# Memory K and V computed token-major, with 512-wide moving weights, in a two-layer decoder step on eight Trainium2 cores

## Chip, cores and metric

One Trainium2 chip, eight cores, one program. Each core handles 256 prompt tokens, a halo of 144 in front of them and 8 sample tokens; the memory projections are computed in full on every core. The metric is the device time in microseconds of the slowest core.

## What is computed

The part of the reference that the change touches is the memory K and V of both layers, from 256 memory tokens of 1024 features:

```python
def memory_kv(mem, g, w, k_gain):
    B, M, _ = mem.shape
    k, v = jnp.split(rms_norm(mem, g) @ w, [MEM_W], axis=-1)      # w: 1024 x 512, K 256 wide, V 256 wide
    k = rms_norm(k.reshape(B, M, MEM_HEADS, HEAD_DIM), k_gain)    # 4 heads of 64
    return k, v.reshape(B, M, MEM_HEADS, HEAD_DIM)
```

`rms_norm(x, g)` is x * rsqrt(mean(x^2) + 1e-6) * g. Behind it come layer A (projections `au` pooling branch, `ag` gates, `aq` memory queries, `am` memory gates, attention to the memory, output `ao`) and layer B (`bk`, `bv`, `bq`, `bqm`, `bg`, `bm`, `bo`) with sliding-window attention and memory attention.

## The kernel before

Weights come in slabs of 512 KB (1024 features by 128 outputs for all projections), 61 in all and in the order of `P` in `STEPS` (lines 105 to 159). `STEPS` is an order written out by hand: every engine walks through it and does its own part of each step. Arithmetic is fp32 with two-part fp32r operands: every operand is split into a high part (a ScalarE copy that rounds to fp32r) and a rest (VectorE subtracts the high part from the original), and a product is three matmuls (`PASSES`: high x high, rest x high, high x rest). `project` (516) does a slab as 8 feature chunks x 3 passes = 24 matmuls, the slab's 128x128 blocks stationary and the tokens moving: 256 columns for memory, 392 or 408 in layer A, 264 in layer B.

A slab's way: SyncE loads it to one of four raw buffers (`load_slab`, 438; it waits until the rest of four slabs earlier is done), ScalarE makes the high part in one of three split buffers (`high`, 727; it waits until TensorE is done with the slab three earlier), VectorE the rest (`rest`, 907). `high` and `rest` of a slab stand three `P` steps ahead of its use.

Memory slabs are `m0k0` to `m1v1` (lines 107 to 114): per layer two slabs of K and two of V. The memory tokens are split once for each layer, with the layer's norm weight applied in the split (`memory_high`, 737, `memory_rest`, 917). ScalarE squares all of memory in one instruction (845), VectorE adds the halves (`add_halves`, 1101, 1120), GpSimd adds on to one chunk (`chunk_sums`, 1263), TensorE sums over partitions (`SM mem`), VectorE and GpSimd make the factors (`variances`, `rsqrt`), TensorE spreads them over rows (`RB rmem`). A K slab goes through `head` (743, squares and a scaled copy on ScalarE), `HS` (sums over each head on TensorE, root on GpSimd), `HX` and `HN`; a V slab is scaled by VectorE and transposed (`TV`). `KW` steps are matmuls on ones with no use for the result.

Then come `XA` (split of x for layer A, 891), `SQ` (squares of x on ScalarE, 893; at `SQ 1` VectorE adds the two halves and GpSimd sums further), `P aq0`, `P aq1`, `SX x` (the sums of x on TensorE) and `P au0`. On ScalarE, a `P` step of a query or K slab calls `head(name)`, which first waits for the slab's matmuls (745). A step's parts on one engine run strictly in the order of `STEPS`; engines meet at semaphores. `Z`, `S`, `T`, `V`, `H` are rings of PSUM banks, with a full and a free semaphore.

## Time and profile before

| | |
|---|---|
| time, median of 2 runs | 317.29 us (317.23 to 317.36) |
| the profiled execution | 317.58 us |
| its span, slowest core (7) | 315.8 us |
| spans of the cores | 313.2 to 315.8 us |
| TensorE, matmul | 304.1 us busy, 96% of the span |
| VectorE | 191.4 us, 61% |
| ScalarE | 157.2 us, 50% |
| GpSimd | 102.7 us, 33% |
| HBM read, written | 37.65 MB, 2.75 MB |

The span runs from the first to the last instruction of a core; the time of the execution has a little around it. A matmul's record lasts longer than its share of a stream, since successive ones overlap; the chain of waits counts a stream from one start to the next. The granted clock is 1.00 at 2.4 GHz and 0.50 at 1.2 GHz. In the rows below PE is TensorE, DVE VectorE, ACT ScalarE, POOL GpSimd; a row reads start, duration, engine, line, operation, output<-inputs, shapes, count, and in square brackets the idle time of the engine ahead of it with what ended it.

### The profile page before, as it was taken

The numbers are of one execution on the slowest core, as the hardware profiler recorded it, in microseconds if no ns is written. First come the engines' busy times: TensorE is split into PE (matmuls) and PEld (weight loads), VectorE is DVE, ScalarE is ACT, GpSimd is POOL, SyncE is SP. The second block draws the span as 40 slices with busy tenths as digits, with TensorE's granted clock in tenths as the row PEclk, the third lists the DMA queues.
The fourth block names the chain that finished last, engine by engine and source line by source line (L and its number), as shares of the span: only waits on it lengthen the run. The fifth ranks groups of instructions, "written<-read, shape, count | busy, mean of one in ns | idle before, by whom it ended". The sixth has DMA issues, their size and how long they took to land.

```text
span 315.8 us, 5500 instructions; the slowest of 8 cores (313.2 to 315.8 us)
## 1 busy us (share of the span) xinstructions
PE 304.1 (96%) x2106; PEld 282.8 (90%) x2106; DVE 191.4 (61%) x362; ACT 157.2 (50%) x313; POOL 102.7 (33%) x101
## 2 busy tenths in 40 slices
PE   6589999999999999999999999999999999999996
PEld 5589999999889997879999999998888888897996
DVE  0666976266655678565555548746576568674561
ACT  1793983336533233433544452547646667774420
POOL 0043026422664892000221235035962552230000
PEclk9687999999999999999999999999999999999999
DMA  6997559310851242322443332344224224233392
GB/s 79 308 316 262 147 197 304 129 66 2 235 181 68 66 136 84 116 68 66 133 136 101 108 126 66 119 149 130 72 68 134 68 66 129 73 97 109 92 258 66
DMA packets 14250, 40.51 MB, mean 128 GB/s; under 512 B 2920, under 2 KB 4720, under 8 KB 14224
## 3 DMA queue, kind: packets, MB, share of 16 engines
q1 hardware_dynamic: 14224, 40.15, 41.4%
q8 instruction: 17, 0.28, 0.4%
q14 instruction: 9, 0.07, 0.1%
HBM read 37.65 MB, written 2.75 MB: 128 GB/s over the span
## 4 chain that ended last, share of the span: by engine, by line
PE 87%; ACT 3%; DVE 3%; DMA 3%; SPq 2%; POOL 2%; issue 1%; ACTq 0%; DVEq 0%; POOLq 0%
PE ps_z L535 62%; PE ps_s L624 4%; PE ps_v L671 4%; PE ps_t L641 3%; PE ps_t L563 3%; DMA tables_sb<-tables 3%; PE ps_z L683 3%; PE ps_t L567 2%; ACT split_a_sb L735 1%; SPq L448 1%; PE ps_h L535 1%; PE ps_h L575 1%; PE ps_s L616 1%; PE ps_v L546 1%; DVE pool_area_sb L1077 1%
## 5 line engine op out<-in xcount | busy, mean ns | idle before, releaser
L535 PE MATMUL ps_z<-split_a_sb,slabs_sb 128*128 128x392 f32 (+3 forms) x744 | 129.4, 333 | 6.6 <-DVE slabs_sb L1115 5.6
L535 PEld LDWEIGHTS ps_z<-split_a_sb,slabs_sb 128*128 128x128 f32 x744 | 122.3, 197 | 10.3 <-DVE slabs_sb L1115 5.8
L535 PE MATMUL ps_z<-split_b_sb,slabs_sb 128*128 128x264 f32 (+2 forms) x672 | 97.5, 303 | 0.0
L535 PEld LDWEIGHTS ps_z<-split_b_sb,slabs_sb 128*128 128x128 f32 x672 | 93.5, 189 | 2.8 <-issue 2.3
L910 DVE TENSOR_TENSOR slabs_sb<-raw_sb,slabs_sb 128x1024 fp32r<-128x1024 f32 x59 | 78.4, 1328 | 26.8 <-ACT slabs_sb L732 26.4
L732 ACT ACTIVATE slabs_sb<-raw_sb 128x1024 fp32r<-128x1024 f32 x59 | 62.1, 1052 | 8.1 <-PE ps_z L535 6.8
L1235 POOL TENSOR_TENSOR attn_sb<-attn_sb,inv_sb 128x1024 f32<-128x1024 f32 (+2 forms) x14 | 23.6, 1688 | 41.2 <-DVE inv_sb L1049 41.2
L759 ACT ACTIVATE turned_sb<-gate_sb 128x392 f32<-128x392 f32 (+1 forms) x16 | 7.6, 478 | 30.2 <-DVE gate_sb L956 30.2
L1024 DVE TENSOR_REDUCE top_sb<-ps_s 128x4 f32<-128x1024 f32 x11 | 13.5, 1225 | 9.6 <-PE ps_s L624 9.6
L735 ACT ACTIVATE split_a_sb<-x_sb,tables_sb 128x408 fp32r<-128x408 f32 (+1 forms) x16 | 9.4, 628 | 19.0 <-DVE x_sb L1099 19.0
L832 ACT ACTIVATE attn_t_sb<-ps_t 128x1024 f32<-128x1024 f32 x11 | 11.2, 1022 | 14.8 <-PE ps_t L641 14.8
L816 ACT ACTIVATE attn_sb<-ps_s,low_sb,rq_b_sb 128x256 f32<-128x256 f32 x32 | 17.6, 557 | 1.9 <-DVE low_sb L1030 1.9
L1206 POOL TENSOR_TENSOR rq_b_sb<-rq_b_sb,power_sb 128x6 f32<-128x6 f32 x8 | 10.6, 1326 | 23.8 <-DVE rq_b_sb L976 23.8
L1252 POOL TENSOR_TENSOR pool_area_sb<-pool_area_sb 128x423 f32<-128x423 f32 (+3 forms) x16 | 17.9, 1122 | 0.8
L1099 DVE TENSOR_TENSOR x_sb<-ps_z,x_sb 128x392 f32<-128x392 f32 (+1 forms) x15 | 7.6, 504 | 11.3 <-PE ps_z L535 11.3
L750 ACT ACTIVATE head_sq_sb<-ps_z 128x264 f32<-128x264 f32 (+2 forms) x16 | 6.6, 414 | 14.9 <-PE ps_z L535 14.9
L1206 POOL TENSOR_TENSOR head_r_sb<-head_r_sb,power_sb 128x4 f32<-128x4 f32 (+1 forms) x6 | 7.5, 1246 | 20.1 <-DVE head_r_sb L976 20.1
L956 DVE SCALAR_TENSOR_TENSOR gate_sb<-ps_z,rstd_sb 128x392 f32<-128x392 f32 (+1 forms) x16 | 8.0, 497 | 8.8 <-PE ps_z L535 8.5
L563 PEld LDWEIGHTS ps_t<-tables_sb,head_sq_sb 128*128 128x128 f32 x96 | 12.0, 191 | 0.0
L641 PE MATMUL ps_t<-tables_sb,attn_sb 128*128 128x128 f32 x88 | 11.9, 279 | 0.0
L563 PE MATMUL ps_t<-tables_sb,head_sq_sb 128*128 128x2 f32 x96 | 11.9, 240 | 0.0
L1277 POOL TENSOR_TENSOR sum_x_sb<-attn_sb 128x392 f32<-128x392 f32 x1 | 1.0, 1029 | 32.1 <-ACT attn_sb L765 32.1
(160 smaller groups left out, 337.3 us busy)
## 6 DMA issues: line engine op xcount, KB each, us to landing
raw_sb<-w SPq DMA_DIRECT2D x59, 512.0 KB, 3.4
x_sb<-x SPq DMA_DIRECT2D x2, 816.0 KB, 9.8
y<-x_sb SPq DMA_DIRECT2D x8, 132.0 KB
gate_sb<-memx SPq DMA_DIRECT2D x4, 256.0 KB, 7.8
mixw_sb<-mix SPq DMA_DIRECT2D x1, 896.0 KB, 7.0
raw_sb<-w SPq DMA_DIRECT2D x2, 256.0 KB, 8.6
km_s_sb<-mem_ks SPq DMA_DIRECT2D x1, 512.0 KB, 6.2
vm_s_sb<-mem_vs SPq DMA_DIRECT2D x1, 512.0 KB, 7.0
```

The lines of the kernel that those rows point to most:

```text
L535: last = mm(bank[:, 0:n], slabs[:, s % SPLIT_SLOTS, ws, kc, :], src[:, xs, kc, col:col + n], start=(i == 0 and ws + xs == 0), stop=(i == K ...
L563: last = mm(ps_t[:, 1, 2 * j:2 * j + 2], head_sq[:, slot, at:at + P], head_sel, start=True, stop=True, skip_group_check=True)
L624: last = mm(ps_s[:, par, c * 256:(c + 1) * 256], w["q"][ROWS[par], w["c0"] + c, cols], keys, start=w["mem"] is not None, stop=True, skip_g ...
L641: last = tr(ps_t[:, kc, e * P:(e + 1) * P], attn[:, i, e, kc * P:(kc + 1) * P], ident)
L671: last = mm(ps_v[ROWS[par], c * P:(c + 1) * P], vals, attn_t[:, i, kc, par * 2 + c, :], start=(kc == 0), stop=(kc == 1), skip_group_check= ...
L732: f(slabs[:, s % SPLIT_SLOTS, 0], raw[:, s % RAW_SLOTS], ACT.Copy).then_inc(high_in, 1)
L816: last = f(attn[:, i, e, :], ps_s[:, e // 2, (e % 2) * 256:(e % 2 + 1) * 256], ACT.Exp, bias=low[:, i, e:e + 1], scale=unit_factors(name)[ ...
L910: ve.tensor_tensor(slabs[:, s % SPLIT_SLOTS, 1], raw[:, s % RAW_SLOTS], slabs[:, s % SPLIT_SLOTS, 0].bitcast(F32), ALU.subtract).then_inc( ...
L1024: own(ve.tensor_reduce(top[:, i, :], ps_s[:, :, :].rearrange("p r (c n) -> p (r c) n", c=2), AX.X, ALU.max))
L1206: return tt(a, a, power[:, 0:a.shape[1]], ALU.pow)
L1235: tt(p_, p_, r, ALU.mult).then_inc(attn_in, 1)
L1252: own(tt(dst[:, start:UW], src[:, start:UW], src[:, start - half:UW - half], ALU.add))
```

## The change

The memory tokens, without the norm weight, become the stationary operand (a chunk of 128 features by a tile of 128 tokens), and a layer's K and V weights side by side, 512 columns, the moving one. Slabs are now pairs of feature chunks, all 512 outputs wide: `m00` to `m03` for layer 0, `m10` to `m13` for layer 1; each is 2 chunks x 3 passes x 2 token tiles = 12 matmuls. Layer 0 is summed in the two banks of `ps_z`, layer 1 in the two of `ps_s`. The norm weight goes into the split of the weights (two instructions for a slab on ScalarE and on VectorE in place of one), and memory is split once for both layers.

The result has tokens on partitions. V is one scaled copy for each tile (`memory_values`). K: ScalarE squares it (`MS`, `key_square`), VectorE sums over each head (`key_sum`), adds the term with epsilon and scales K by the root, which GpSimd takes (`MF`: `key_factors`, `memory_keys`), four transposes bring it to feature-major (`MT`), and ScalarE copies it out with the gain (`key_rows`). The squares of memory are GpSimd's (two products of 1024 columns, then a sum of 1024 ahead of `chunk_sums`). `XA` is in four steps of two chunks, x is loaded in four parts, the first memory pair is loaded ahead of the tables. `SQ 0` and `SQ 1` stand behind `P aq0`, and `MF 1` behind them; `MT mk1` stands ahead of `SX x`. `RB rmem`, `KW 6`, `XM` and the memory slabs' `HS`, `HX`, `HN`, `TV` are gone. The diff's core:

```diff
-MEM0 = ["m0k0", "m0k1", "m0v0", "m0v1"]
-MEM1 = ["m1k0", "m1k1", "m1v0", "m1v1"]
+MEM = [f"m{layer}{pair}" for layer in range(2) for pair in range(4)]
...
-KW 14 | P m0k0
-P m0k1 | KW 6 | SM mem | HS m0k0 | XM 0 | HX m0k0
-P m0v0 | RB rmem | HS m0k1 | HN m0k0 | XM 1 | HX m0k1
-P m0v1 | TV m0v0 | HN m0k1 | XA 0
-P m1k0 | TV m0v1 | XA 1
-P m1k1 | HS m1k0 | HX m1k0 | SQ 0
-P m1v0 | HS m1k1 | HN m1k0 | HX m1k1 | SQ 1
-P m1v1 | TV m1v0 | HN m1k1
-P aq0 | TV m1v1
-P aq1 | SX x | HS aq0
+KW 14 | P m00
+P m01
+P m02
+P m03 | MS 0
+P m10 | SM mem | MF 0 | XA 0
+P m11 | XA 1
+P m12 | XA 2 | MT mk0
+P m13 | XA 3 | MS 1
+P aq0 | SQ 0 | SQ 1 | MF 1
+P aq1 | MT mk1 | SX x | HS aq0
 P au0 | RB rx | HS aq1 | HX aq0
...
+            def load_memory(q):
                 two = slice(2 * q, 2 * q + 2)
                 dma(memx[:, two], io["memx"][:, two]).then_inc(mem_in[q], 16)
-                if q < 2:
-                    dma(raw[:, 0, HALVES[q]], io["w"][0, :, HALVES[q]]).then_inc(first_in[q], 16)
-            load_slab(1)
+            load_memory(0)
+            dma(tables[:, 0:gains], io["tables"][:, 0:gains]).then_inc(gains_in, 16)
+            for h in range(2):
+                dma(raw[:, 0, HALVES[h]], io["w"][0, :, HALVES[h]]).then_inc(first_in[h], 16)
+            for q in range(1, 4):
+                load_memory(q)
+                load_slab(q)
             dma(tables[:, gains:early], io["tables"][:, gains:early]).then_inc(early_in, 16)
-            for s in range(2, 5):
+            for s in range(4, len(SLABS)):
                 load_slab(s)
-            dma(x[:, 0:4], io["x"][:, 0:4]).then_inc(x_in[0], 16)
-            load_slab(5)
-            dma(x[:, 4:8], io["x"][:, 4:8]).then_inc(x_in[1], 16)
-            for s in range(6, len(SLABS)):
-                load_slab(s)
+                if s < 8:
+                    two = slice(2 * s - 8, 2 * s - 6)
+                    dma(x[:, two], io["x"][:, two]).then_inc(x_in[s - 4], 16)
...
+            def project_memory(name):
+                s, layer, pair = SLAB[name], int(name[1]), int(name[2])
+                if s > 0:
+                    pe.wait_ge(low_in, s + 1)
+                for j in range(2):
+                    kc = 2 * pair + j
+                    if s == 0:
+                        pe.wait_ge(low_in if j else first_low, 1)
+                    if layer == 0:
+                        pe.wait_ge(xm_low, kc + 1)
+                    for ws, xs in PASSES:
+                        for tile in range(2):
+                            last = mm(memory_bank(layer, tile), x_m[:, xs, kc, tile * P:(tile + 1) * P],
+                                      slabs[:, s % SPLIT_SLOTS, ws, HALVES[j]].rearrange("p k n -> p (k n)"),
+                                      start=(kc == 0 and ws + xs == 0), stop=(kc == KC - 1 and xs == 1))
+                last.then_inc(mem_done, 1)
+            def key_transposes(name):
+                layer = int(name[2])
+                pe.wait_ge(keys_in, layer + 1)
+                T.wait_free(pe, name)
+                for c in range(2):
+                    for tile in range(2):
+                        last = tr(ps_t[:, 0, (2 * c + tile) * P:(2 * c + tile + 1) * P],
+                                  key_n[layer][:, (2 * tile + c) * P:(2 * tile + c + 1) * P], ident)
+                last.then_inc(T.full[0], 1)
...
+                    if name == AQ[0]:
+                        pe.wait_ge(keys_in, 1)
...
+                if name == UNITS[0]:
+                    pe.wait_ge(keys_in, 2)
...
-                f(slabs[:, s % SPLIT_SLOTS, 0], raw[:, s % RAW_SLOTS], ACT.Copy).then_inc(high_in, 1)
+                    slab_used(act, s - SPLIT_SLOTS)
+                if SLABS[s] in MEM:
+                    memory_weights_high(s, 0)
+                    memory_weights_high(s, 1).then_inc(high_in, 1)
+                else:
+                    f(slabs[:, s % SPLIT_SLOTS, 0], raw[:, s % RAW_SLOTS], ACT.Copy).then_inc(high_in, 1)
+            def memory_weights_high(s, j):
+                return f(slabs[:, s % SPLIT_SLOTS, 0, HALVES[j]], raw[:, s % RAW_SLOTS, HALVES[j]], ACT.Copy,
+                         scale=tb("gain_m")[:, 2 * s + j:2 * s + j + 1])
             def split_high(dst, src, gains, kc, signal):
                 f(dst[:, 0, kc, :], src, ACT.Copy, scale=gains[:, kc:kc + 1]).then_inc(signal, 1)
-            def memory_high(layer, kcs=range(KC)):
-                gains = tb("gain_m")[:, layer * KC:(layer + 1) * KC]
-                for kc in kcs:
-                    act.wait_ge(mem_in[kc // 2], 16)
-                    split_high((x_m0, x_m1)[layer], memx[:, kc, :], gains, kc, xm_high)
+            def memory_high(pair):
+                act.wait_ge(mem_in[pair], 16)
+                for kc in (2 * pair, 2 * pair + 1):
+                    f(x_m[:, 0, kc, :], memx[:, kc, :], ACT.Copy).then_inc(xm_high, 1)
+            def key_square(layer):
+                act.wait_ge(mem_done, 4 * layer + 4)
+                f(key_sq.rearrange("p (t n) -> p t n", t=2), memory_bank(layer)[:, :, 0:2 * P], ACT.Square).then_inc(key_squares, 1)
+            def memory_values(layer):
+                act.wait_ge(token_rstd, SS["mem"])
+                for tile in range(2):
+                    last = f(vm[:, layer, tile, :], memory_bank(layer, tile)[:, 2 * P:4 * P], ACT.Copy, scale=rstd_t[:, 0, tile:tile + 1])
+                last.then_inc(values_in, 1)
+            def key_rows(name):
+                layer = int(name[2])
+                T.wait_full(act, name)
+                f(km[:, layer].rearrange("p c n -> p (c n)"), ps_t[:, 0, :], ACT.Copy, scale=tb("head_mk")[:, layer:layer + 1])\
+                    .then_inc(T.free[0], 1)
...
-            for h, kcs in enumerate(HALVES):
-                memory_high(0, range(2 * h, 2 * h + 2))
+            memory_high(0)
+            for h in range(2):
                 act.wait_ge(first_in[h], 16)
-                f(slabs[:, 0, 0, kcs], raw[:, 0, kcs], ACT.Copy).then_inc(high_in if h else first_high, 1)
-            memory_high(0, range(4, 8))
-            high(1)
-            act.wait_ge(early_in, 16)
-            f(squares_m, memx, ACT.Square).then_inc(mem_squares, 1)
-            high(2)
+                memory_weights_high(0, h).then_inc(high_in if h else first_high, 1)
+            for s in range(1, 3):
+                memory_high(s)
+                high(s)
+            memory_high(3)
             coming = len(SLABS)
             for kind, name in STEPS:
-                if kind in ("SC", "P", "XM", "MX", "GB") and coming < len(SLABS):
+                if kind in ("SC", "P", "MX", "GB") and coming < len(SLABS):
                     high(coming)
...
+                elif kind == "MS":
+                    key_square(int(name))
+                elif kind == "MF":
+                    memory_values(int(name))
+                elif kind == "MT":
+                    key_rows(name)
...
-                elif kind == "XM":
-                    memory_high(1, range(4 * int(name), 4 * int(name) + 4))
                 elif kind == "XA":
-                    half = int(name)
-                    act.wait_ge(x_in[half], 16)
-                    Z.wait_full(act, MEM0[-1])
-                    for kc in range(4 * half, 4 * half + 4):
+                    act.wait_ge(x_in[int(name)], 16)
+                    for kc in (2 * int(name), 2 * int(name) + 1):
                         split_high(x_a, x[:, kc, :], tb("gain_a"), kc, xa_high)
                 elif kind == "SQ":
...
+                if SLABS[s] in MEM:
+                    memory_weights_rest(s, 0)
+                    memory_weights_rest(s, 1).then_inc(low_in, 1)
+                else:
+                    ve.tensor_tensor(slabs[:, s % SPLIT_SLOTS, 1], raw[:, s % RAW_SLOTS], slabs[:, s % SPLIT_SLOTS, 0].bitcast(F32),
+                                     ALU.subtract).then_inc(low_in, 1)
+            def memory_weights_rest(s, j):
+                return ve.scalar_tensor_tensor(slabs[:, s % SPLIT_SLOTS, 1, HALVES[j]], raw[:, s % RAW_SLOTS, HALVES[j]],
+                                               tb("gain_m")[:, 2 * s + j:2 * s + j + 1],
+                                               slabs[:, s % SPLIT_SLOTS, 0, HALVES[j]].bitcast(F32), ALU.mult, ALU.subtract)
             def split_rest(dst, src, gains, kc, signal):
                 ve.scalar_tensor_tensor(dst[:, 1, kc, :], src, gains[:, kc:kc + 1], dst[:, 0, kc, :].bitcast(F32),
                                         ALU.mult, ALU.subtract).then_inc(signal, 1)
-            def memory_rest(layer, kcs=range(KC)):
-                gains = tb("gain_m")[:, layer * KC:(layer + 1) * KC]
-                for kc in kcs:
-                    dve.wait_ge(xm_high, layer * KC + kc + 1)
-                    split_rest((x_m0, x_m1)[layer], memx[:, kc, :], gains, kc, xm_low)
+            def memory_rest(pair):
+                for kc in (2 * pair, 2 * pair + 1):
+                    dve.wait_ge(xm_high, kc + 1)
+                    ve.tensor_tensor(x_m[:, 1, kc, :], memx[:, kc, :], x_m[:, 0, kc, :].bitcast(F32), ALU.subtract).then_inc(xm_low, 1)
...
+            def key_sum(layer):
+                dve.wait_ge(key_squares, layer + 1)
+                own(ve.tensor_reduce(key_r[:, layer], key_sq.rearrange("p (t h d) -> p t h d", t=2, d=HD), AX.X, ALU.add))
+            def key_factors(layer):
+                own.wait()
+                dve.wait_ge(e2_in, 1)
+                ve.scalar_tensor_tensor(key_r[:, layer], key_r[:, layer], 1.0 / HD,
+                                        e2_t[:, 0, 0:2].rearrange("p (t h) -> p t h", h=1).to_broadcast([P, 2, 4]), ALU.mult, ALU.add)\
+                    .then_inc(key_sums, 1)
+            def memory_keys(layer):
+                dve.wait_ge(key_rstd, layer + 1)
+                dve.wait_ge(values_in, layer + 1)
+                ve.tensor_tensor(key_n[layer].rearrange("p (t h d) -> p t h d", t=2, d=HD),
+                                 memory_bank(layer)[:, :, 0:2 * P].rearrange("p t (h d) -> p t h d", d=HD),
+                                 key_r[:, layer].rearrange("p t (h d) -> p t h d", d=1).to_broadcast([P, 2, 4, HD]), ALU.mult)\
+                    .then_inc(keys_in, 1)
...
+                elif kind == "MS":
+                    key_sum(int(name))
+                elif kind == "MF":
+                    key_factors(int(name))
+                    memory_keys(int(name))
                 elif kind == "XA":
-                    for kc in range(4 * int(name), 4 * int(name) + 4):
...
-            pool.wait_ge(half_sums, 1)
-            chunk_sums(squares_m.rearrange("p k n -> p (k n)"), NMEM, sum_m)
+            squares_f = squares_m.rearrange("p k n -> p (k n)")
+            for half in range(2):
+                for pair in (2 * half, 2 * half + 1):
+                    pool.wait_ge(mem_in[pair], 16)
+                cols = slice(4 * half * NMEM, 4 * (half + 1) * NMEM)
+                own(tt(squares_f[:, cols], memx[:, 4 * half:4 * half + 4].rearrange("p k n -> p (k n)"),
+                       memx[:, 4 * half:4 * half + 4].rearrange("p k n -> p (k n)"), ALU.mult))
+            own.wait()
+            own(tt(squares_f[:, 0:4 * NMEM], squares_f[:, 0:4 * NMEM], squares_f[:, 4 * NMEM:], ALU.add))
+            own.wait()
+            chunk_sums(squares_f, NMEM, sum_m)
...
-                    pool.wait_ge(half_sums, 2)
+                    pool.wait_ge(half_sums, 1)
                     chunk_sums(attn_flat[0], NX, sum_x)
...
+                elif kind == "MF":
+                    pool.wait_ge(key_sums, int(name) + 1)
+                    rsqrt(key_r[:, int(name)].rearrange("p t h -> p (t h)")).then_inc(key_rstd, 1)
```

Elsewhere the diff puts the two layers' weights in the new order on the host, removes memory's cases from `width`, `moving`, `head_blocks`, `token_factors` and `head_norm`, lets `slab_used` and `GH` wait on `mem_done`, and lets the output of memory K and V wait on the new semaphores.

## Rows read from the trace of the kernel before

**Rows 1.** The spans and granted clocks of the cores.

```profile
core 5: 313.2 us, clock 0.989
...
core 7: 315.8 us, clock 0.984
```

**Rows 2.** The chain of waits, in order of time: start us, us, what.

```profile
29.01 2.88 PE ps_z L535 x24
...
50.65 4.28 PE ps_z L535 x24
...
54.92 1.01 PE ps_v L546 x10
```

**Rows 3.** TensorE's timeline, core 7: start us, us, instructions, idle time before them.

```profile
11.47 8.72 PE L535 MATMUL ps_z<-split_a_sb,slabs_sb 128*128 128x256 f32 x48 [5.64 <-DVE slabs_sb L1115]
...
22.64 0.61 PE L546 MATMUL ps_v<-ones_sb,head_w_sb 128*128 128x1 f32 x4 [1.12 <-POOL head_w_sb L1267]
...
45.90 4.53 PE L535 MATMUL ps_z<-split_a_sb,slabs_sb 128*128 128x392 f32 x24
...
56.69 4.68 PE L535 MATMUL ps_z<-split_a_sb,slabs_sb 128*128 128x408 f32 x24
```

**Rows 4.** TensorE's timeline on core 5.

```profile
43.38 4.53 PE L535 MATMUL ps_z<-split_a_sb,slabs_sb 128*128 128x392 f32 x24
```

**Rows 5.** TensorE's timeline at 230 us: wide bf16 matmuls, and eight transposes.

```profile
230.91 0.59 PE L616 MATMUL ps_s<-masks_sb,ident_sb 128*128 128x512 bf16 x2
...
232.50 1.09 PE L641 MATMUL ps_t<-tables_sb,attn_sb 128*128 128x128 f32 x8
```

**Rows 6.** Windows, TensorE: stretch, its length, busy, granted clock, DMA share, GB/s.

```profile
12.00:16.00 4.00, 4.00 (x21) 0.50 1.02 336
...
17.00:18.00 1.00, 1.00 (x8) 0.68 1.13 310
...
24.00:25.00 1.00, 1.00 (x9) 0.73 0.90 280
...
27.00:28.00 1.00, 1.00 (x7) 0.56 0.78 311
```

**Rows 7.** GpSimd's timeline: sums, roots, and one product of 1024 columns.

```profile
18.80 2.12 POOL L1265 TENSOR_TENSOR turned_sb<-turned_sb 128x512 f32<-128x512 f32 x1 [17.96 <-DVE turned_sb L1103]
...
23.73 0.71 POOL L1206 TENSOR_TENSOR rstd_t_sb<-rstd_t_sb,power_sb 128x2 f32<-128x2 f32 x1 [1.14 <-DVE e_t_sb L931]
...
47.49 2.86 POOL L1265 TENSOR_TENSOR attn_sb<-attn_sb 128x816 f32<-128x816 f32 x1 [2.17 <-DVE attn_sb L1103]
...
50.43 1.94 POOL L1267 TENSOR_TENSOR sum_x_sb<-attn_sb 128x408 f32<-128x408 f32 x1
...
63.36 1.64 POOL L1206 TENSOR_TENSOR rq_a_sb<-rq_a_sb,power_sb 128x8 f32<-128x8 f32 x1 [3.71 <-DVE rq_a_sb L976]
...
85.93 1.89 POOL L1235 TENSOR_TENSOR attn_sb<-attn_sb,inv_sb 128x1024 f32<-128x1024 f32 x1 [2.11 <-DVE inv_sb L1049]
```

**Rows 8.** VectorE's timeline: rests of slabs and of x, and a sum.

```profile
15.04 1.22 DVE L910 TENSOR_TENSOR slabs_sb<-raw_sb,slabs_sb 128x1024 fp32r<-128x1024 f32 x1 [0.56 <-ACT slabs_sb L732]
...
19.96 2.05 DVE L910 TENSOR_TENSOR slabs_sb<-raw_sb,slabs_sb 128x1024 fp32r<-128x1024 f32 x1 [0.17 <-ACT slabs_sb L732]
...
33.79 2.30 DVE L914 SCALAR_TENSOR_TENSOR split_a_sb<-x_sb,tables_sb,split_a_sb 128x408 fp32r<-128x408 f32 x4
...
45.56 1.85 DVE L1103 TENSOR_TENSOR attn_sb<-attn_sb,attn_t_sb 128x1632 f32<-128x1632 f32 x1
```

**Rows 9.** The page's slices (40 of 7.9 us): what the DMA engines moved.

```profile
GB/s 79 308 316 262 147 197 304 129 66 2 235 181 68 66 136 84 116 68 66 133 136 101 108 126 66 119 149 130 72 68 134 68 66 129 73 97 109 92 258 66
```

**Rows 10.** ScalarE's timeline: a square of x, and the head of `aq0`.

```profile
40.05 1.58 ACT L895 ACTIVATE attn_sb<-x_sb 128x1632 f32<-128x1632 f32 x1
...
50.47 0.50 ACT L750 ACTIVATE head_sq_sb<-ps_z 128x392 f32<-128x392 f32 x1 [3.22 <-PE ps_z L535]
...
51.33 0.39 ACT L777 ACTIVATE vm_sb<-ps_t 128x256 f32<-128x256 f32 x1
```

127 lines of the change are left out of this document (59 added, 68 removed).

## The prediction

> **What bounds the kernel now.** I read the cores first [rows 1]: the slowest, core 7, spans 315.8 us, the fastest 313.2. The page's busy line has TensorE far ahead of the others, so the question is where its gaps and its slow-clock time lie. The chain of waits shows it: up to 24 us there are hops through DMA, ScalarE, VectorE and GpSimd (the last are the sums of the memory squares, which GpSimd begins at 18.8 [rows 7]); from 50 us it is one TensorE piece after another, as in [rows 2], to the end. The timeline of TensorE [rows 3] gives two marks that I carry through: `aq0` starts at 45.90 and `au0` at 56.69. Is a saving ahead of `au0` passed on to the end? On core 5 `aq0` starts at 43.38 [rows 4], 2.5 us ahead of core 7, and its span is 2.6 us shorter: one for one. Behind `au0`'s start the change alters only which semaphores a few waits name. So the sum is: when does `au0` start, and at which clock. The profiled execution took 317.58 us in all (span 315.8), 0.3 above the median of 317.29; I add the change of the span to 317.3.
>
> **Removed and added on TensorE.** Before, a memory slab is 24 matmuls of 256 columns, 2.88 us in the chain [rows 2], 0.120 each; a slab of 392 is 4.28, or 0.178, so 0.43 ns per further column. After, a slab is 12 matmuls of 512. The trace has no such fp32r matmul. By the slope it takes 0.120 + 256 x 0.43 ns = 0.230; two bf16 ones of 512 columns end 0.59 after the first began, one alone being 0.38, so 0.21 apart [rows 5]. I take 0.22: 2.65 a slab, 21.2 for eight (20.2 to 22.1), against 8 x 2.88 = 23.0. Gone too are the head sums, widened rows and transposes of eight slabs, the `RB rmem` rows and six keep-warm matmuls. In their place come twice four transposes; eight take 1.09 or less [rows 5], so 0.5 for four. The Trainium skill (TensorE: Matmul & The Clock Gate, Back-to-back issue gap) gives columns / 2.4 GHz + 2.5 ns, 0.216 us here; by it eight slabs would be 20.7 us, 0.5 less than my sum. No row has that shape.
>
> **The front if TensorE alone sets it.** The first matmul comes at 11.47 now [rows 3]; the first memory pair is asked for ahead of the tables, 0.45 earlier: 11.0. From 12 to 16 the granted clock is 0.50, its lower level of 1.2 GHz, and its mean of 0.68 between 17 and 18 puts the rise at 17.6 [rows 6]; TensorE had been idle for 5.64 us [rows 3]. I keep those 6.2 us of work at half speed, 3.1 lost. Then 11.0 + 3.1 + 21.2 + 0.6 (four sums, `SM`) + 0.5 (`mk0`) = 36.4 for the start of `aq0`, 9.5 ahead of 45.90.
>
> **The front if VectorE sets it.** The squares of memory leave ScalarE and become GpSimd work: four instructions of 1024, 1024, 1024 and 512 columns and one of 256. GpSimd alone needs 1.89 for 1024 [rows 7]. But beside VectorE it took 2.12 for 512 and 2.86 for 816, and VectorE's slab rest, which is 1.22 alone [rows 8], took 2.05 during the first of these sums [rows 7, 8]. That is as if their two-input instructions took turns. The slabs stream at about 310 GB/s (the page's GB/s slices two and three [rows 9]), so the last memory pair, 2.66 MB into the queue, lands near 16.5. Behind it GpSimd has 2.0 + 2.1 + 1.1 + 0.6 = 5.8 and VectorE the rests of slabs 2 to 5 and of the last pair: a half slab with the gain folded in is 0.65 (half of 1.22 and a little for the second instruction's start), so 4 x 1.3 + 0.8 = 6.0. Taking turns, both are done at 28.4. Then, in VectorE's order: key sums 0.7, rest of slab 6 1.3, variances 0.4, to 30.8; GpSimd's token root 0.71 and key root (8 columns) 1.64 [rows 7] with hops to 33.3; the keys 0.7; two rests of x 1.1 (four are 2.30 [rows 8]); rest of slab 7 1.3: 36.4. Only then can `m13` run (2.65): `aq0` at 39.0. ScalarE, which waits in `MF 0` for the token root, is through slab 7 by 33. I take 39.0, as the trace shows the taking of turns, and keep 36.4 as the lower end. The Trainium skill (GPSIMD Engine Reference, Engine selection) speaks against this move: elementwise work with two inputs belongs on VectorE, being about twice as slow on GpSimd. With the page's 4.5 us for 2048 columns the GpSimd part would be 8.4 rather than 7.9 us.
>
> **What is late next: the squares of x.** This is the step on which the forecast hangs. Before, `SQ 0` and `SQ 1` stand two slabs ahead of `aq0`: ScalarE did the first at 40.05 [rows 10], and GpSimd had ended the x sums at 52.4 [rows 7], ahead of `SX x` at 54.9 [rows 2], so TensorE did not wait. After, they stand behind `P aq0`, where ScalarE first does `head("aq0")`, which waits until TensorE has finished `aq0`. From there everything is a chain, and the keys of layer 1 now queue behind it on GpSimd and ahead of `SX x` on TensorE:
> `aq0`'s matmuls to ScalarE's start 4.57 (45.90 to 50.47 [rows 3, 10]) from 39.0: 43.6;
> head of `aq0` 0.86 (50.47 to 51.33 [rows 10]);
> two squares of x, 1.58 each [rows 10], the first 1.46 ahead of the second as they overlap: 3.04;
> VectorE's halves 1.85 [rows 8], with a hop 1.9;
> GpSimd's 816 and 408 columns at 1024's rate and without VectorE beside it (it waits for the key root): 1.6 + 0.9 = 2.5, hop 0.1;
> GpSimd's key root 1.64, hop 0.1;
> VectorE's `memory_keys` 0.7, hop 0.05;
> `MT mk1` 0.5, hop 0.1; `SX x` and `HS aq0` 1.9, as from 54.8 to 56.7 now [rows 2, 3].
> Sum behind 43.6: 13.4, so `au0` starts at 57.0 against 56.69: +0.3. The 7 us won at `aq0` (45.90 to 39.0) go back. TensorE meanwhile has only `aq1` (4.5), so it idles from 48.1 to 54.5, 6.4 us. `rest("am0")`, `high` and the slab loads behind these waits come out no later than now and are not needed before `am0`.
>
> **The clock.** The nearest row is the idle time ahead of the first slab: 5.6 us, after which the clock was at 1.2 GHz. In this trace a low stretch covered 6.2 us of work (to 17.6) or 3.4 (the means 0.73 and 0.56 of [rows 6] put it from 24.5 to 27.9). So 3.0 to 6.6 us of work behind the stall run at half speed, less or more by where in the idle time the clock falls: 1.5 to 3.3 lost. I take 2.4. All of it is on the path. Sum: +0.3 + 2.4 = +2.7; 317.3 + 2.7 = 320.0 us, a span of 318.5. Moved DMAs (x in four parts, tables later) cost nothing: four rests of x are no earlier than 34, while the 7.1 MB up to x's last part have landed by 31 at the rate of [rows 9].
>
> **Rivals.**
> - A, the forecast: front won, given back at `SX x`, plus a clock drop. 320.0. Chance 0.60.
> - B, the turns cost little and TensorE alone sets the front: `aq0` at 36.4, 2.6 earlier, all else the same: 317.4, down to 316.2 with the shorter low stretch. For it: VectorE is idle in part there now; against it: its 2.05 us rest [rows 8]. Chance 0.16.
> - C, slower: the clock falls twice, once more in the front, where TensorE waits for `mk0` and `m13` (31 to 36, some 3 us idle in two pieces), and stays low for the longer stretch each time. Now, core 7 dropped at 24.5 after only 1.12 us idle [rows 3]. Price 3.3 more in front, 0.9 more behind: 324.2. It decides from 6.3 us above now, so from 3.6 above A. Chance 0.12.
> - D, the stall comes but the clock stays up, or falls with its end in it: 317.6. Chance 0.09.
> - E, faster by over 2%: `au0` before 50.4. It needs `aq0` some 5 us ahead of A, near the 31 us at which x's last part lands, and no clock drop behind the stall: 310. Chance 0.03.
>
> **The numbers.** Ends of the range: below, B with its short stretch and matmuls at 0.21 (316.2 - 1.0 = 315.2); above, A with GpSimd's x sums at the contended 2.86 + 1.94 [rows 7] (+2.3) and the longer stretch (+0.9), 323.2, and C at 324.2. I give 315.5 to 324.0. About 2% is what a measurement of this kernel can tell from no change, 311.0 to 323.6. Faster 0.03 (E); slower 0.11 (most of C, a tail of A); same 0.86.
>
> **What would show it.** Right: `aq0` starts 6 to 9 us earlier; `MT mk1` or `SX x` ends an idle time of 5 to 8 us on TensorE, and going back from there the chain reads VectorE, GpSimd, VectorE, ScalarE; the granted clock is half at the start of `au0`. The step on the turns is right if the rests of slabs 3 to 5 last well over 1.4 us together with GpSimd's squares. The forecast is wrong if `SX x` follows `aq1` directly, or if `aq0` starts before 36 or after 42.

## The result and the profile after

The changed kernel takes 326.15 us (median of nine executions, 325.55 to 327.36), the kernel before beside it 317.25 (median of six). The ratio of the means is 1.0292, with a 95% interval of 1.0272 to 1.0313: slower by 2.9%. Forecast were 320.0, with a range to 324.0. The comparisons here and below leave out executions in which one die ran at a lower clock; where few were left, the text says how many.

The cores of the kernel after, in the profiled execution of 325.55 us; they answer to [rows 1]:

```profile
core 3: 323.8 us, clock 0.963
...
core 7: 321.8 us, clock 0.968
```

The eight spans are 6.0 to 9.4 us longer than before, and the granted clock fell from 0.984 or more to 0.962 to 0.973. The slowest is core 3 now. TensorE's timeline on it, against [rows 3]:

```profile
10.44 8.57 PE L538 MATMUL ps_z<-slabs_sb,split_b_sb 128*128 128x512 f32 x24 [3.54 <-DVE slabs_sb L987]
22.21 7.37 PE L538 MATMUL ps_z<-slabs_sb,split_b_sb 128*128 128x512 f32 x24 [3.21 <-DVE slabs_sb L987]
...
32.51 5.75 PE L538 MATMUL ps_s<-slabs_sb,split_b_sb 128*128 128x512 f32 x24
...
41.64 8.74 PE L570 MATMUL ps_z<-split_a_sb,slabs_sb 128*128 128x392 f32 x48
57.39 1.12 PE L550 MATMUL ps_t<-tables_sb,pool_area_sb 128*128 128x128 f32 x4 [7.01 <-DVE pool_area_sb L1017]
58.30 2.13 PE L581 MATMUL ps_v<-ones_sb,sum_x_sb 128*128 128x1 f32 x10
60.29 1.85 PE L598 MATMUL ps_t<-tables_sb,head_sq_sb 128*128 128x2 f32 x8
62.00 7.28 PE L570 MATMUL ps_z<-split_a_sb,slabs_sb 128*128 128x408 f32 x24
69.11 0.71 PE L589 MATMUL ps_v<-tables_sb,rstd_t_sb 128*128 128x128 f32 x5
```

Four marks lie in it. `aq0` starts at 41.64 (44.32 on this core before, so 2.7 us were won). TensorE then does two slabs and stands still for 7.01 us until `MT mk1` at 57.39. `au0` starts at 62.00 and takes 7.28 us where [rows 3] have 4.68. `RB rx` (L589) starts at 69.11; before, it was at 59.58 on this core (`au0` at 55.07 and 4.51 more). That is 9.5 us later, and the span of this core is 9.4 us longer (314.4 before): as forecast, nothing behind this point gives or takes. From `RB rx` to the end it is 254.6 to 254.8 us on every core, before and after. From `aq0` to `RB rx` it was 15.3 us on every core before, and is 26.5 to 27.5 now.

The chain of waits of the same core across the gap, start and us, which answers to [rows 2]:

```profile
14.76 4.59 DVE split_b_sb L998 x2
19.35 2.82 DVE slabs_sb L987 x2
22.17 0.04 issue
22.21 7.39 PE ps_z L538 x24
...
47.10 1.46 ACT attn_sb L963
48.56 1.46 ACT attn_t_sb L963
...
50.04 1.87 DVE attn_sb L1198
...
51.98 1.91 POOL attn_sb L1361
...
53.96 1.04 POOL sum_x_sb L1363
55.00 1.62 POOL key_r_sb L1302
...
56.64 0.70 DVE pool_area_sb L1017
```

The second half of it is the chain that the prediction listed, link by link. Its first half is not in the prediction: two splits of memory, 128x256 each, took 4.59 us on VectorE, and TensorE waited behind them. GpSimd's timeline shows what ran beside them:

```profile
10.55 2.27 POOL L1370 TENSOR_TENSOR turned_sb<-gate_sb 128x1024 f32<-128x1024 f32 x1 [9.71 <-DMA gate_sb<-memx]
14.19 2.33 POOL L1370 TENSOR_TENSOR turned_sb<-gate_sb 128x1024 f32<-128x1024 f32 x1 [1.36 <-DMA gate_sb<-memx]
16.59 2.48 POOL L1373 TENSOR_TENSOR turned_sb<-turned_sb 128x1024 f32<-128x1024 f32 x1
19.15 1.33 POOL L1361 TENSOR_TENSOR turned_sb<-turned_sb 128x512 f32<-128x512 f32 x1
```

VectorE's splits of the second and third pair of chunks stand beside them, and the view of their line has the shortest, median and longest of the eight in ns:

```profile
10.99 2.45 DVE L998 TENSOR_TENSOR split_b_sb<-gate_sb,split_b_sb 128x256 fp32r<-128x256 f32 x2
...
14.69 4.66 DVE L998 TENSOR_TENSOR split_b_sb<-gate_sb,split_b_sb 128x256 fp32r<-128x256 f32 x2
...
L998 DVE TENSOR_TENSOR split_b_sb<-gate_sb,split_b_sb x8: 411/421/2629, 7.9 to 22.4; 128x256 fp32r<-128x256 f32 x8
```

The same instruction takes 0.42 us, or up to 2.63 when one of GpSimd's instructions is under way. It ends right behind GpSimd's: the pair of 4.59 us in the chain ends at 19.35, and GpSimd's sum at 19.07 (16.59 + 2.48), 0.28 us ahead. The first split of the pair ends at 16.80, and GpSimd's product at 16.52, again 0.28 ahead. GpSimd's own suffer less: its two products took 1.89 to 2.33 us over the eight cores, against 1.89 for 1024 columns in [rows 7].

Windows of core 3 (stretch, length, TensorE busy and instructions, then PEld, VectorE, ScalarE and GpSimd alike, granted clock, DMA share, GB/s), against [rows 6]:

```profile
20.00:22.00 2.00, 0.00 (x0) 0.00 (x0) 2.00 (x2) 0.44 (x1) 1.53 (x2) 1.00 0.23 83
...
24.00:26.00 2.00, 2.00 (x6) 1.58 (x5) 1.48 (x3) 0.00 (x0) 0.00 (x0) 0.50 1.15 289
...
54.00:56.00 2.00, 0.00 (x0) 0.00 (x0) 0.00 (x0) 0.00 (x0) 2.00 (x2) 0.51 0.00 0
...
62.00:64.00 2.00, 2.00 (x7) 1.95 (x8) 1.30 (x2) 0.00 (x0) 1.73 (x2) 0.50 0.02 6
...
66.00:68.00 2.00, 2.00 (x9) 1.95 (x7) 0.00 (x0) 0.00 (x0) 0.00 (x0) 0.58 0.30 121
```

The clock is at its lower level again from about 23 to 27, behind the 3.21 us of idle time, and from 54 to past 67, behind and through the long gap.

### The profile page after: what moved, and what is told of

The parts are those of the page before. It is cut to its first block, busy times and chain, and to the rows that moved or that the text cites. A ratio compares the mean times of both kernels' runs of the same rounds, so it can differ in the third digit from the quotient of the medians.

```text
span 323.8 us, 5187 instructions; the slowest of 8 cores (320.2 to 323.8 us)
## 1 busy us (share of the span) xinstructions
PE 305.2 (94%) x1972; PEld 278.3 (86%) x1972; DVE 191.4 (59%) x350; ACT 153.8 (47%) x306; POOL 106.2 (33%) x102
## 4 chain that ended last, share of the span: by engine, by line
PE 83%; DVE 9%; DMA 2%; ACT 2%; POOL 2%; issue 1%; SPq 0%; ACTq 0%
PE ps_z L570 56%; PE ps_s L663 4%; PE ps_v L710 3%; PE ps_t L680 3%; DVE slabs_sb L987 3%; PE ps_z L722 3%; PE ps_t L598 3%; PE ps_z L538 2%; DMA raw_sb<-w 2%; DVE split_b_sb L998 2%; PE ps_t L602 1%; POOL key_r_sb L1302 1%; PE ps_h L570 1%; PE ps_s L538 1%; PE ps_v L581 1%
## 5 line engine op out<-in xcount | busy, mean ns | idle before, releaser
L570 PE MATMUL ps_z<-split_a_sb,slabs_sb 128*128 128x392 f32 (+2 forms) x648 | 115.3, 336 | 1.0 <-DVE split_a_sb L1188 0.6
L570 PEld LDWEIGHTS ps_z<-split_a_sb,slabs_sb 128*128 128x128 f32 x648 | 109.1, 192 | 4.7 <-issue 2.0
L570 PE MATMUL ps_z<-split_b_sb,slabs_sb 128*128 128x264 f32 (+1 forms) x576 | 85.0, 306 | 0.0
L570 PEld LDWEIGHTS ps_z<-split_b_sb,slabs_sb 128*128 128x128 f32 x576 | 81.8, 188 | 2.8 <-issue 2.3
L982 DVE TENSOR_TENSOR slabs_sb<-raw_sb,slabs_sb 128x1024 fp32r<-128x1024 f32 x52 | 67.9, 1305 | 24.4 <-ACT slabs_sb L779 24.1
L538 PE MATMUL ps_z<-slabs_sb,split_b_sb 128*128 128x512 f32 x48 | 15.9, 505 | 6.7 <-DVE slabs_sb L987 6.7
L538 PEld LDWEIGHTS ps_z<-slabs_sb,split_b_sb 128*128 128x128 f32 x48 | 12.1, 256 | 10.4 <-DVE slabs_sb L987 7.4
L783 ACT ACTIVATE slabs_sb<-raw_sb,tables_sb 128x512 fp32r<-128x512 f32 x16 | 10.8, 718 | 9.9 <-PE ps_z L538 8.7
L987 DVE SCALAR_TENSOR_TENSOR slabs_sb<-raw_sb,tables_sb,slabs_sb 128x512 fp32r<-128x512 f32 x16 | 12.7, 838 | 4.3 <-ACT slabs_sb L783 4.3
L998 DVE TENSOR_TENSOR split_b_sb<-gate_sb,split_b_sb 128x256 fp32r<-128x256 f32 x8 | 8.6, 1116 | 6.6 <-ACT split_b_sb L792 6.6
```

The source lines that it names most:

```text
L538: last = mm(memory_bank(layer, tile), x_m[:, xs, kc, tile * P:(tile + 1) * P], slabs[:, s % SPLIT_SLOTS, ws, HALVES[j]].rearrange("p k n - ...
L570: last = mm(bank[:, 0:n], slabs[:, s % SPLIT_SLOTS, ws, kc, :], src[:, xs, kc, col:col + n], start=(i == 0 and ws + xs == 0), stop=(i == K ...
L982: ve.tensor_tensor(slabs[:, s % SPLIT_SLOTS, 1], raw[:, s % RAW_SLOTS], slabs[:, s % SPLIT_SLOTS, 0].bitcast(F32), ALU.subtract).then_inc( ...
L987: return ve.scalar_tensor_tensor(slabs[:, s % SPLIT_SLOTS, 1, HALVES[j]], raw[:, s % RAW_SLOTS, HALVES[j]], tb("gain_m")[:, 2 * s + j:2 * ...
L998: ve.tensor_tensor(x_m[:, 1, kc, :], memx[:, kc, :], x_m[:, 0, kc, :].bitcast(F32), ALU.subtract).then_inc(xm_low, 1)
```

## The experiments

The theory after the result: (1) the squares of x behind `P aq0` make the 7 us gap and cost the larger part; (2) the clock falls in that gap and takes more than was priced; (3) the memory squares on GpSimd hold up VectorE ahead of the first slabs. The rivals: the gap comes from the keys of layer 1, not from the squares; the front is bound by TensorE or the transfers, whatever GpSimd does; the clock falls at the small matmuls with or without a gap.

Four runs (squares of x early, memory squares on ScalarE, warm matmuls, small squares) came from a chip on which the kernel before takes 322.0 us, with a granted clock of 0.95 to 0.97 on most cores, and on which the unaltered change was not timed. So their ratios of 1.010 to 1.012 stand against the kernel before, cannot be told from one another and cannot be set against the change's 1.029; the marks in their traces say more. Each row of marks is from one profiled execution. The marks of all runs, medians over the eight cores, ratios to the kernel before on the same chip:

| run | ratio [95%] | `aq0` starts | idle ahead of `mk1` or `SX x` | `au0` takes, by core | `aq0` to `RB rx` |
|---|---|---|---|---|---|
| before | 1 | 44.5 | 0 | 4.7 | 15.3 |
| after | 1.029 [1.027, 1.031] | 40.5 | 7.0 | 6.3 to 7.3 | 27.0 |
| after, again | 1.025 [1.023, 1.028] | 40.4 | 7.0 | 6.6 to 7.2 | 27.3 |
| squares of x early | 1.010 [1.006, 1.014] | 39.8 | 2.6 to 4.1 | 6.5 to 7.2 | 23.9 |
| memory squares on ScalarE | 1.011 [1.007, 1.016] | 38.0 | 6.5 to 7.0 | 6.2 to 7.4 | 26.9 |
| warm matmuls in the gap | 1.011 [1.003, 1.020] | 40.9 | 0 to 1.2 | 4.7 once, else 6.0 to 7.5 | 24.8 |
| small squares on GpSimd | 1.012 [1.003, 1.021] | 37.1 | 6.5 to 7.0 | 6.2 to 7.3 | 27.4 |
| before, squares of x late | 1.030 [1.026, 1.033] | 44.2 | 5.4 | 6.0 to 7.0 | 24.7 |
| both, keys later | 0.993 [0.990, 0.996] | 37.0 | 1.2 | 4.7 once, else 6.0 to 7.4 | 18.1 |
| the same, warm start | 0.994 [0.991, 0.998] | 37.0 | 1.2 | 6.1 to 7.5 | 18.1 |
| no wait, ScalarE, second timing | 0.984 [0.981, 0.988] | 37.7 | 0 | 4.7 on four, 6.2 on four | 15.9 |
| no wait, GpSimd | 0.996 [0.993, 0.999] | 41.7 | 0 | 4.7 on seven, 6.2 on one | 15.1 |
| head sums later | not settled | 36.9 | 0 | 4.7 | 15.0 |

The change once more, as a control:

> The changed kernel itself, unaltered, so that the other kernels of this set have it beside them on the same chip. Every theory: 2 to 3.5% slower than the kernel before, aq0 starting 2 to 7 us earlier than before on each core and RB rx 26 to 28 us after aq0's start, against 15.3 before.

Measured: 325.68 us against 317.24, and 27.3 us from `aq0` to `RB rx`, both as expected. The kernel before with late squares, the kernel with both causes mended and its warm start, below, ran on the same chip.

**The squares of x alone, in the kernel before.** The strongest test of (1): everything of the kernel before, but these two steps where the change has them.

```
-... | HX m1k0 | SQ 0
+... | HX m1k0
-... | HX m1k1 | SQ 1
+... | HX m1k1
-P aq0 | TV m1v1
+P aq0 | SQ 0 | SQ 1 | TV m1v1
```

> The kernel before with only SQ 0 and SQ 1 moved behind P aq0, where the change has them. Theory (their place alone makes a wait at SX x, as ScalarE first waits for aq0): from aq0's matmuls to SX x it takes 4.6 + 0.9 + 3.0 + 1.9 + 3.0 = 13.4 us instead of 8.9, a wait of 4.5 us, and the clock falls in it for some 7 to 13 us of work: RB rx comes 22 to 25 us after aq0's start instead of 15.3, and the time is 7 to 9 us above the kernel before. Rival (in the changed kernel the keys of layer 1 make the wait, not the squares of x): under 2 us above.

Measured: 326.5 us (three executions), ratio 1.0295 [1.0256, 1.0334]; the rival (under 2 us) falls, and the wait is 5.4 us where 4.5 was expected. TensorE on core 0:

```profile
48.20 4.50 PE L535 MATMUL ps_z<-split_a_sb,slabs_sb 128*128 128x392 f32 x24
58.11 2.29 PE L546 MATMUL ps_v<-ones_sb,sum_x_sb 128*128 128x1 f32 x10 [5.41 <-POOL sum_x_sb L1267]
60.26 1.85 PE L563 MATMUL ps_t<-tables_sb,head_sq_sb 128*128 128x2 f32 x8
61.97 6.60 PE L535 MATMUL ps_z<-split_a_sb,slabs_sb 128*128 128x408 f32 x24
```

A gap of 5.41 us ended by the sums of x, then `SX x` in 2.29 us where it takes 1.17 at full clock, and `au0` in 6.60. The move alone costs about as much as the whole change (325.7 us on this chip). The change wins 4.0 us in the front, but loses 2.3 more than this kernel behind `aq0` (27.0 against 24.7), where the keys lengthen the chain. Of the 9.4 us by which `RB rx` is later here (24.7 less 15.3 behind `aq0`), 5.5 lie ahead of `SX x`, nearly all of it the gap, and 3.9 are the clock: `SX x` 1.1, `HS aq0` 0.8, `au0` 1.9.

**The squares of x early, in the kernel after.**

```
-P m13 | XA 3 | MS 1
-P aq0 | SQ 0 | SQ 1 | MF 1
+P m13 | XA 3 | MS 1 | SQ 0 | SQ 1
+P aq0 | MF 1
```

> The changed kernel with SQ 0 and SQ 1 moved from behind P aq0 to the end of the P m13 line, nothing else. Theory (the squares of x are late because ScalarE first waits for aq0): TensorE's 7.0 us wait ahead of mk1 shrinks to about 3, and with a shorter idle time the clock may stay up. au0 starts near 56 instead of 62, and takes 4.7 instead of 7.3: 317 us, 9 less than the changed kernel; 321 if the clock still falls. Rival (the keys of layer 1 alone set that wait: MF 1 stands where it stood): the wait stays at 6 us or more, 325 to 326 us.

Measured: the gap shrinks to 2.6 to 4.1 us, and 23.9 us lie between `aq0` and `RB rx`, 3.1 fewer; `au0` is slow on all cores still, and the time is 325.8 us against 322.0, 3.8 more, as expected (321 against 317.3) for a clock that still falls. The gap still ends with the keys of layer 1 (`MT mk1`). So (1) holds for the larger part of the gap, 2.6 to 4.1 us of it are the keys' by themselves, and a gap of that length brings the clock down as one of 7 does.

**Warm matmuls in the gap.** 52 keep-warm matmuls of 128 columns between `P aq1` and `MT mk1`.

```
-P aq1 | MT mk1 | SX x | HS aq0
+P aq1 | KW 26 | MT mk1 | SX x | HS aq0
```

> The changed kernel with 52 matmul instructions on ones (26 keep-warm calls, into ps_h, some 6.5 us at the full clock) between P aq1 and MT mk1, where TensorE otherwise idles for 7.0 us. Theory (5 of the 12 us lost there are the low clock behind the idle time, and the wait itself is not TensorE's): mk1 still starts at 57.4, the granted clock stays at 1.00 from 50 to 70, au0 takes 4.7 instead of 7.3 us, and the time is 321 us. Rival (the clock falls for another reason than idleness, or these matmuls do not count): 326 us or more.

Measured: `mk1` starts no later (16.6 us from `aq0` to `SX x`, as in the kernel after), `MT mk1` takes 0.66 to 0.70 us in place of 1.12 and `SX x` 1.17 to 1.39 in place of 2.13 on all eight cores, and 2.2 us come back where 5 were expected. But `au0` took 4.70 us on core 4 alone, 6.0 or more elsewhere. The expectation was half met: with the gap filled the clock falls later and costs less, but it still falls on seven of eight cores. On three of them 0.4 to 1.2 us of idle time were left behind the warm matmuls.

**The memory squares back on ScalarE,** in one instruction, with VectorE adding the halves, as before.

```
+            f(squares_m, memx, ACT.Square).then_inc(mem_squares, 1)
...
+            dve.wait_ge(mem_squares, 1)
+            add_halves(...)
...
-                own(tt(squares_f[:, cols], memx..., memx..., ALU.mult))
```

> The changed kernel with memory squared as in the kernel before: one ScalarE instruction, VectorE adds the halves, GpSimd has only the 512 and 256 column sums. Theory (VectorE's splits are held up by GpSimd's instructions, 6.9 us in two places): the two pairs of memory rests that took 2.45 and 4.66 us take 0.8, the 3.2 us idle time of TensorE ahead of the third slab is gone, with it the second low stretch of the clock (3.7 us at half speed), and aq0 starts near 37 instead of 41.7: 321 us. The wait at mk1 stays at 7 us, as its chain begins at aq0's end. Rival (the DMA is late for slab 2, not VectorE): aq0 starts at 41 or later and the time stays at 325 to 326.

**The squares left on GpSimd, in small pieces:** twelve instructions of 256 columns in place of three of 1024.

```
-                own(tt(squares_f[:, cols], memx[:, 4 * half:4 * half + 4]..., ALU.mult))
+                for kc in range(4 * half, 4 * half + 4):
+                    own(tt(squares_m[:, kc, :], memx[:, kc, :], memx[:, kc, :], ALU.mult))
```

> The changed kernel with GpSimd's two products and one sum of 1024 columns cut into twelve instructions of 256, the same work. Theory (a VectorE instruction with two SBUF inputs waits for the end of the GpSimd instruction under way, whatever its length): VectorE gets in between them, the four memory rests that waited 2.3 us each wait at most 0.7, aq0 starts 2 to 3 us earlier and the time falls to about 323. Rival (the engines share the port element by element, so only the amount of work counts): no change, 326; or with twelve instructions' overhead more.

Both bring `aq0` forward, to 38.0 and 37.1, and leave the gap as it was. The unaltered change has 40.5 on other chips, and the two runs on this chip that leave the front alone have 39.8 and 40.9, so the gain is 2 to 4 us. The times are 325.8 and 326.7 us (seven and three executions) against 322.0. The eight splits of memory on VectorE, in the run with small squares:

```profile
L998 DVE TENSOR_TENSOR split_b_sb<-gate_sb,split_b_sb x8: 419/508/953, 7.4 to 20.6; 128x256 fp32r<-128x256 f32 x8
```

The longest is 0.95 us, not 2.63 (0.83 to 0.96 over the cores); with the squares on ScalarE (the run without waits, timed again, below) it is 0.43:

```profile
L1001 DVE TENSOR_TENSOR split_b_sb<-gate_sb,split_b_sb x8: 415/418/426, 7.7 to 18.7; 128x256 fp32r<-128x256 f32 x8
```

GpSimd did the same work in both ways; only the length of one instruction differs, and the longest wait goes with it. That speaks against an even sharing, which was the prediction's step, and against the transfers as what sets the front. It costs GpSimd time: on core 3 four squares of 256 columns take 2.7 and 3.2 us, one of 1024 took 2.3. And yet `aq0` comes as early as with the squares on ScalarE, so it was the waiting of VectorE that cost, and not GpSimd's own pace.

**Both, and the keys later.** The memory squares on ScalarE, `SQ 0 | SQ 1` ahead of `MS 1` on the line of `P m13`, `MT mk1` behind `RB rx`.

```
-P m13 | XA 3 | MS 1
-P aq0 | SQ 0 | SQ 1 | MF 1
-P aq1 | MT mk1 | SX x | HS aq0
-P au0 | RB rx | HS aq1 | HX aq0
+P m13 | XA 3 | SQ 0 | SQ 1 | MS 1
+P aq0 | MF 1
+P aq1 | SX x | HS aq0
+P au0 | RB rx | MT mk1 | HS aq1 | HX aq0
```

> The changed kernel with three edits: memory squared on ScalarE again; SQ 0 and SQ 1 ahead of MS 1 in the P m13 line; MT mk1 behind RB rx. Theory (both causes are orders and places, the token-major projection itself is a gain): aq0 starts near 37.5 (35 to 39 over the cores), no wait at SX x, RB rx 15 to 16 us behind aq0's start, au0 at the full clock: 14 us less than the changed kernel and 6 to 7 less than the kernel before (a ratio near 0.98). Rival (the clock falls there whatever the order, for instance by the many small matmuls): RB rx 18 us or more behind aq0's start and a time within 1% of the kernel before.

> The kernel of the run before it in this set with 20 keep-warm calls at the start in place of 14, 12 more matmul instructions, some 2 us, so that TensorE idles 0 to 1.5 us ahead of the first memory slab rather than 2 to 3.5. Theory (the front's first low stretch comes from that idle time and costs what it halves): the first slabs take 3.0 rather than 4.5 to 5.5 us on most cores and the time falls by 1 to 2 us. Rival (matmuls on ones do not hold the clock, or VectorE sets the front anyway): within 0.7 us of the run before.

Measured: 315.0 us, ratio 0.9929 [0.9900, 0.9958], 0.7% faster than the kernel before and 3.3% than the change. `aq0` came where the theory had it (37.0), but the rest went to the rival: 18.1 us from `aq0` to `RB rx` and a time within 1% of the kernel before. TensorE on core 2:

```profile
37.43 8.74 PE L570 MATMUL ps_z<-split_a_sb,slabs_sb 128*128 128x392 f32 x48
47.40 1.41 PE L581 MATMUL ps_v<-ones_sb,sum_x_sb 128*128 128x1 f32 x10 [1.23 <-POOL sum_x_sb L1366]
48.67 1.85 PE L598 MATMUL ps_t<-tables_sb,head_sq_sb 128*128 128x2 f32 x8
50.38 6.91 PE L570 MATMUL ps_z<-split_a_sb,slabs_sb 128*128 128x408 f32 x24
```

A wait of 1.23 us is left, and still `au0` takes 6.9. As a wait was left, this run can't tell the rival's cause (the small matmuls) from the wait. The warm start (`KW 20` for `KW 14`) bought nothing: 0.9943 [0.9906, 0.9980], `aq0` at 37.0 in both, as its rival had it.

**No wait at all.** `SQ 0` goes into ScalarE's idle 2.5 us on the line of `P m10`, `SQ 1` ahead of `MS 1`, `MT mk1` to the end of `au0`'s line; once with the memory squares on ScalarE, once on GpSimd as the change has them.

```
+P m10 | SM mem | SQ 0 | MF 0 | XA 0
...
+P m13 | XA 3 | SQ 1 | MS 1
+P aq0 | MF 1
+P aq1 | SX x | HS aq0
+P au0 | RB rx | HS aq1 | HX aq0 | MT mk1
```

> The kernel after with four things moved: the squares of the memory on ScalarE again; SQ 0 on the line of P m10, in ScalarE's idle time of 2.5 us there; SQ 1 on the line of P m13, ahead of MS 1; MT mk1 at the end of the line of P au0, behind HX aq0. The kernel with the keys later and the squares of x early (0.7% under the kernel before) still has 1.2 us of idle TensorE ahead of SX x and 0.9 us ahead of HS aq1, and on seven of eight cores its au0 takes 6.2 to 7.4 us instead of 4.7. Theory: SX x ends that wait as its chain starts 1.5 us earlier, so that no idle time stands between aq1 and the twenty small matmuls; au0 then takes 4.7 us on all cores as in the kernel before, from the start of aq0 to RB rx 15.3 us (16.6 to 19.7 there), and the time falls by 1.2 + 0.9 + about 1.5 us, to 311.5 (ratio 0.982). Rival: the clock falls at the small matmuls whether a wait stands ahead of them or not; au0 stays at 6.2 us or more and the time falls by the waits alone, to 313.5 (0.988).

> The same order as the run with no wait ahead of SX x, but with the squares of the memory on GpSimd, as the change has them. The difference between the two is the price of these squares alone, with the stretch behind aq1 undisturbed. Theory (a VectorE instruction with two operands in SBUF waits for the GpSimd instruction under way): aq0 starts 2 to 4 us later than in the other run and VectorE's pairs of memory rests take 2.4 to 4.7 us again in place of 0.8; the time is 2.5 to 4 us above the other's, 314 to 315.5 (ratio about 0.992). Rival (the squares on GpSimd are free as VectorE has time to spare, and the loss of the change lies behind aq1 alone): both runs agree within 1 us.

> The kernel with no wait ahead of SX x and the squares of the memory on ScalarE, timed again as only two undisturbed runs stood behind it. Theory: 312.8 to 313.8, 0.987 of the kernel before, as the first time. Rival: the two runs were lucky and it is as the kernel with the squares of x early and a 1.2 us wait, 0.993.

Measured with ScalarE: 312.84 and 313.82 the first time (two executions), then 312.10 (six, on another chip), ratio 0.9840 [0.9805, 0.9875]: the fastest version, 1.6% under the kernel before, between the 311.5 of the theory and the 313.5 of the rival. With GpSimd: 316.2 (four executions of 315.96 to 316.87), ratio 0.9963 [0.9933, 0.9993], a little more than the 314 to 315.5 expected. On this chip the two differ by 2.9 us (316.2 against 313.3), by the two ratios it would be 3.9, and their `aq0` differ by 3.8 (41.7 against 37.9): the price of the squares on GpSimd, with the same order of steps. What follows `aq0` is not quite alike, since `au0` was slow on four cores in the one and on one in the other. The rival by which these squares were free falls.

TensorE has no idle time between `aq0` and `RB rx` in either. On core 0 of the first:

```profile
38.02 8.74 PE L570 MATMUL ps_z<-split_a_sb,slabs_sb 128*128 128x392 f32 x48
46.60 1.25 PE L581 MATMUL ps_v<-ones_sb,sum_x_sb 128*128 128x1 f32 x10
47.72 1.03 PE L598 MATMUL ps_t<-tables_sb,head_sq_sb 128*128 128x2 f32 x8
48.61 6.24 PE L570 MATMUL ps_z<-split_a_sb,slabs_sb 128*128 128x408 f32 x24
```

and its windows:

```profile
46.00:48.00 2.00, 2.00 (x18) 1.86 (x16) 0.55 (x1) 1.20 (x3) 1.90 (x2) 1.00 0.71 166
48.00:50.00 2.00, 2.00 (x11) 1.97 (x11) 1.70 (x2) 0.72 (x1) 0.27 (x1) 0.68 0.29 107
50.00:52.00 2.00, 2.00 (x7) 1.95 (x7) 1.74 (x6) 0.00 (x0) 1.44 (x2) 0.50 0.38 78
```

TensorE is busy for 2.00 of 2.00 us throughout, and the clock falls in the middle, behind eighteen small matmuls. It did so on four of eight cores (6.2 us for `au0`, 4.7 on the others), and on four again in the second timing; the rival was right on half the cores and the theory on the other half. But the same eighteen, as close together, stand ahead of `au0` in the kernel before, where it takes 4.68 us on all eight cores, and in the run with the squares on GpSimd, where it took 6.24 on core 0 alone. Core 3 of that run:

```profile
51.03 1.24 PE L581 MATMUL ps_v<-ones_sb,sum_x_sb 128*128 128x1 f32 x10
52.12 1.03 PE L598 MATMUL ps_t<-tables_sb,head_sq_sb 128*128 128x2 f32 x8
53.02 4.68 PE L570 MATMUL ps_z<-split_a_sb,slabs_sb 128*128 128x408 f32 x24
...
59.76 0.63 PE L550 MATMUL ps_t<-tables_sb,pool_area_sb 128*128 128x128 f32 x4 [0.73 <-DVE rq_a_sb L1075]
```

So the small matmuls by themselves do not bring the clock down, and what else it takes stays open. The last line shows a price of the new order: `MT mk1` now stands behind `RB rx` and waits 0.73 us there. From `RB rx` to the end it is 255.9 us in the runs without a wait, 1.3 more than the 254.6 of the kernel before and of the change.

**Head sums later.** Do the small matmuls do it? `HS aq0` moves behind `au0`, so that ten stand ahead of `au0` and not eighteen.

```
-P aq1 | SX x | HS aq0
-P au0 | RB rx | HS aq1 | HX aq0 | MT mk1
+P aq1 | SX x
+P au0 | HS aq0 | RB rx | HS aq1 | HX aq0 | MT mk1
```

> The same with HS aq0 moved from between P aq1 and P au0 to behind P au0. In the run before, au0 took 6.2 us in place of 4.7 on four of eight cores though TensorE was busy without a gap, right behind SX x and HS aq0 (eighteen small matmuls, 2.1 us). Theory: the clock falls for the small matmuls in a row; with ten of them (1.2 us) ahead of au0, au0 takes 4.7 us on all eight cores, and the fall, if there is one, moves to HS aq0, RB rx and HS aq1 behind au0; the time is 1 to 1.5 us lower, 311.9, if it does not move there. Rival: it moves there and costs the same, 313.3, and au1 or am0 shows the 6 us.

Measured: `au0` takes 4.7 us on all eight cores, as expected. But the factors that `HS aq0` feeds now come late, so TensorE waits for VectorE behind `RB rx`, and the clock falls there. On core 0:

```profile
53.92 1.84 PE L598 MATMUL ps_t<-tables_sb,head_sq_sb 128*128 128x2 f32 x8 [1.51 <-DVE rq_a_sb L1076]
...
56.85 6.18 PE L570 MATMUL ps_z<-split_a_sb,slabs_sb 128*128 128x392 f32 x24
```

`am0`, at 56.85, takes 6.18 us in place of 4.5, and on seven of eight cores it takes 5.6 or more. One execution took 315.31, against 311.2 to 314.4 for the same without the move. That is too few to settle the time, but it speaks for the rival (it moves and costs the same), or worse.

## Why the prediction was wrong

**What held.** The rule that `au0`'s start and clock set the end. The new gap, its place and its length: forecast from 48.1 to 54.5, 6.4 us; measured 7.01 on every core. The chain across it, ScalarE, VectorE, GpSimd, VectorE: 15.5 us forecast from the start of `aq0` to `MT mk1` (39.0 to 54.5), 15.75 measured (41.64 to 57.39). The run of the kernel before with late squares shows that they cause it. Of the signs named, the idle time with its chain and the half clock at `au0` came; `aq0` came 2.7 us (core 3) to 5.6 us (core 7) earlier and not 6 to 9, and of the rests of slabs only that of slab 2 was long (2.82 us in the chain), those of 3 and 4 not. The mechanism behind `aq0` was right; the front and the clock were not.

**The step on the turns failed.** It read "Taking turns, both are done at 28.4", and from this "`aq0` at 39.0". It spread the contention evenly over both engines and treated VectorE's total as the bound. It also let the squares begin at 16.5, when the last pair of memory would land; on core 7 GpSimd began its second product at 14.21, and its first, which the step left out, at 9.47. The runs show in its place: GpSimd goes on nearly unhindered, and VectorE's instruction with two operands stands until GpSimd's is over. VectorE was not short of time: from 25.5 on it waits for others (2.80 us idle ahead of slab 5's rest at 28.28). But its waits fell ahead of the first slabs: memory splits of 0.42 us took up to 2.63, all eight 8.6 us in place of 3.4, and the rest of slab 2 waited too. TensorE stood still for 3.21 us until 22.21, with six of eight slabs undone and the clock falling again: 24 matmuls took 7.37 us, 1.6 more than the 5.75 of the same number later. From 22.21 on it is TensorE without a gap to `aq0`: 7.21, 2.73, 0.36, 5.58, 0.69 and 2.86 us, which is 19.4, to 41.64. So the bound of the front was TensorE with a late start, not VectorE's total, and `aq0` came 2.6 us later than forecast on core 3 (1.35 on core 7, for which it was worked out). The prediction's chain of the keys is there too: from the end of `m03` it runs over ScalarE, VectorE and GpSimd to the rest of slab 7, 9.1 us (29.6 to 38.74). It ends just ahead of `m13`:

```profile
37.41 1.34 DVE slabs_sb L987 x2
...
38.78 3.02 PE ps_s L538 x12
```

TensorE had then just finished `mk0` (38.09 and 0.60 more), so the two ways are equally long here, and both begin with the late TensorE.

This also bears on the matmul: 2.73 to 2.86 us a slab of twelve, 0.228 to 0.238 each, where 0.22 was taken and the slope of [rows 2] gave 0.230. By the slope eight slabs would have been 22.1; the low choice from the bf16 row left out some 1 us of work.

**The clock's term failed as well.** It read "1.5 to 3.3 lost. I take 2.4." Measured on core 3 behind the gap: from `mk1` to `au0` 4.61 us instead of 2.5, and `au0` to `RB rx` 7.11 instead of 4.5, so 4.7 us; on core 7 4.1 (4.61, and 60.71 to 67.22). The term took the length of a low stretch from the front of the kernel before, 3.4 to 6.2 us of work. Here it covered 10 us of work, from 57.4 to some 67.5, and the first half of that was small transposes and sums, not slabs. Whether the kind of work or the length of the gap makes the stretch long was not tried by itself. For the fall, eighteen small matmuls against ten ahead of `au0` made a difference in one pair of runs, and the same eighteen did nothing in the kernel before.

**The sum again, by measured terms,** on core 3: 320.0, plus 2.6 for `aq0`, 0.25 for the chain, 2.3 for the clock (4.7 less 2.4), and 0.85 because the median lies 2.35 us above the profiled span and 1.5 were added: 326.0, against 326.15. Of the miss of 6.15, 2.6 are the front's and 2.3 the clock's. One low stretch behind the first slabs was priced and two came: rival C had this, with 324.2 and a chance of 0.12, but put the other at 31 to 36, for other waits, where it came at 23 to 27 and took 1.6 us. The prediction was worked out on core 7; there its terms miss 3.3 us (1.35, 0.25 and 1.7), and that another core is the slowest adds 2.0. Why it is core 3 was not settled. That `aq0` came as near to 39.0 as it did is luck in part, since the way to it was not the one that the sum had followed.

**What the contention cost.** VectorE's splits show it, 2.63 us at most for 0.42. The Trainium skill (GPSIMD Engine Reference, Key points) says that GpSimd shares its SBUF interfaces with VectorE and that VectorE's instructions with two SBUF inputs contend with it. With that the traces agree, and here it falls mostly on VectorE, whose instructions were the short ones. The advice of the Trainium skill (GPSIMD Engine Reference, Engine selection) that such work belongs on VectorE was taken in the prediction for a matter of 0.5 us. The pair of runs without waits prices the squares on GpSimd at 2.9 us or more. The small squares were slower on GpSimd and yet `aq0` came no later, so little of that price is GpSimd's own pace.

**What became of the gain.** The front was to win and did: 4.0 us at `aq0` in the median of the cores, 6.8 without the squares on GpSimd. The change with its order put right is level with the kernel before (0.996): its `aq0` is 2.8 us earlier, but 1.3 of them go behind `RB rx`, where the keys of layer 1 stand now. With the squares on ScalarE as well it is 1.6% faster: the order in which the change puts the squares and the keys costs 10 us (326.15 against 316.2). Whether earlier squares and later keys would also have helped the kernel before was not tried, so how much of the 1.6% is the new form of the memory's matmuls stays open.

## What to carry to other kernels

Do not price two engines that hold each other up by their totals: ask which instruction stands behind which, at what time, and what the waiting one feeds. A long instruction on GpSimd ahead of short ones on VectorE's critical path can cost what is left of its own length each time; cut it up, or give it to an engine that holds nobody up, as ScalarE here. A step that only feeds a late use still has to be issued before the engine's queue comes to a long wait: `SQ 0` and `SQ 1` cost 9 us by standing behind one head. And with a gap on TensorE goes a clock term that need not be smaller than the gap: it was 4.7 us behind one of 7.0, and 3.4 on core 2 behind one of 1.2 (19.7 us from `aq0` to `RB rx`, less 15.1 and the gap).

## What the runs showed of the hardware

- A two-operand instruction on VectorE (128x256, 0.42 us) took up to 2.63 us while GpSimd ran one of 128x1024 (2.48 us), and ended 0.28 us behind it; with GpSimd's cut to 128x256 the longest was 0.95.
- TensorE's clock fell with the engine busy for 2.00 of 2.00 us, behind eighteen matmuls of one or two columns, on four of eight cores in each of two profiles; with ten of them on none. The same eighteen left it up on all cores of the kernel before and on seven of eight with the memory squares on GpSimd.
- 52 keep-warm matmuls of 128 columns in the 7 us gap brought `MT mk1` behind it from 1.12 to 0.66 to 0.70 us on all cores, but `au0` (4.7 us at full clock) still took 6.0 to 7.5 on seven of eight.
- From `RB rx` on, the eight cores of a run and the two kernels agree within 0.2 us (254.6 to 254.8), whatever clock and waits stood ahead of it.
